# Half of the scan's turns of values and scaled queries as TensorE transposes, and the order of the steps redrawn

## The edit

In `keys`, for the backward direction (d = 1) the value is turned by `transpose` and the scaled query by a matmul with the identity; for the forward direction (d = 0) it is the other way round. Source, destination and identity are the same in either form. Beside this, all four lists of steps are written anew: the same steps in another order. Among other things, the steps `low_rank 1`, `key_square 1` and `key_norm 1` no longer stand beside the projection but at the start of `PLAN`, and the VectorE's `sub 0` steps 9 to 30 stand behind tile 14 instead of between the tiles.

```diff
--- before.py
+++ after.py
@@ -352,51 +352,48 @@
 
         PLAN = """
-            decay 1 0 / gram 0 1 / key_norm 1 1 / decay 1 1 / mix 1 / keys 0 1 / turn 0 / off 0 / kk 1 0 / kk 1 1 / init 0 / factors 1 0 /
-            factors 1 1 / xloc 0 1 / merge_a 0 / merge_b 0 / key_square 2 0 / operands 1 0 / operands 1 1 / gram 0 0 / keys 0 0 / diag 1 / wqx 0 1 /
-            bonus 1 / sub 1 1-3 / gram 0 2 / key_norm 2 0 / sub 1 4-5 / keys 0 2 / sub 1 6 / mr 0 1 / sub 1 7 / xloc 0 0 / key_square 2 1 / sub 1 8 /
-            low_rank 2 0 0 / sub 1 9 / xloc 0 2 / sub 1 10 / chain 0 2 / low_rank 2 1 0 / wqx 0 0 / sub 1 11-12 / decay 2 0 / wqx 0 2 / sub 1 13 /
-            keys 0 3 / mr 0 0 / gram 0 3 / keys 0 4 / gram 0 4 / sub 1 14 / xloc 0 3 / chain 0 0 / sub 1 15 / chain 0 3 / mr 0 2 / sub 1 16 /
-            wqx 0 3 / low_rank 2 0 1 / decay 2 1 / sub 1 17 / chain 0 1 / chain 0 4 / sub 1 18 / xloc 0 4 / key_norm 2 1 / sub 1 19-20 / wqx 0 4 /
...
-            chain 3 5 / chain 3 6 / state_out 3 / chain 3 7 / y 3 2 / head_gain 2 / mr 3 4 / head_bias 2 / y 3 3 / chain 3 8 / head_bonus 2 /
-            head_stats 3 / y 3 1 / y 3 4 / head_centre 3 / head_scale 3 / head_gain 3 / head_bias 3 / head_bonus 3
+            gram 0 1 / low_rank 1 0 0 / low_rank 1 1 0 / decay 1 0 / low_rank 1 0 1 / decay 1 1 / keys 0 1 / gram 0 0 / key_square 1 0 /
+            key_norm 1 0 / low_rank 1 1 1 / key_square 1 1 / key_norm 1 1 / xloc 0 1 / keys 0 0 / mix 1 / xloc 0 0 / init 0 / factors 1 0 / turn 0 /
+            off 0 / factors 1 1 / merge_a 0 / kk 1 0 / kk 1 1 / merge_b 0 / operands 1 0 / operands 1 1 / gram 0 2 / gram 0 3 / diag 1 / wqx 0 1 /
+            keys 0 2 / bonus 1 / sub 1 1-6 / xloc 0 2 / sub 1 7-9 / low_rank 2 0 0 / mr 0 1 / sub 1 10-12 / wqx 0 0 / keys 0 3 / mr 0 0 /
+            sub 1 13-14 / wqx 0 2 / chain 0 2 / gram 0 4 / low_rank 2 1 0 / sub 1 15 / chain 0 0 / chain 0 3 / sub 1 16-18 / low_rank 2 0 1 /
+            key_square 2 0 / keys 0 4 / xloc 0 3 / sub 1 19 / mr 0 2 / chain 0 1 / decay 2 0 / wqx 0 3 / decay 2 1 / low_rank 2 1 1 / chain 0 4 /
+            xloc 0 4 / sub 1 20 / key_square 2 1 / mr 0 3 / sub 1 21 / wqx 0 4 / chain 0 5 / sub 1 22-23 / y 0 0 / key_norm 2 0 / key_norm 2 1 /
...
+            head_gain 2 / chain 3 7 / head_bias 2 / y 3 2 / y 3 3 / chain 3 8 / head_bonus 2 / y 3 1 / y 3 4 / head_stats 3 / state_out 3 /
+            head_centre 3 / head_scale 3 / head_gain 3 / head_bias 3 / head_bonus 3
         """
         PE_BESIDE = """
-            proj 11 0-2 / low_rank 0 0 0 / proj 11 3-5 / low_rank 0 1 0 / proj 11 6 / low_rank 0 0 1 / proj 11 7 / low_rank 0 1 1 / ada 10 /
-            proj 12 0 / key_norm 0 0 / key_norm 0 1 / proj 12 1-7 / proj 13 0-3 / diag 0 / proj 13 4 / bonus 0 / proj 13 5 / low_rank 1 0 0 /
-            proj 13 6-7 / low_rank 1 1 0 / key_square 1 0 / key_square 1 1 / ada 11 / proj 14 0-5 / low_rank 1 0 1 / proj 14 6-7 / low_rank 1 1 1 /
-            key_norm 1 0
+            proj 11 0-4 / low_rank 0 0 0 / proj 11 5-6 / low_rank 0 1 0 / proj 11 7 / ada 10 / proj 12 0-1 / low_rank 0 0 1 / proj 12 2-3 /
+            low_rank 0 1 1 / proj 12 4-5 / key_norm 0 0 / proj 12 6-7 / key_norm 0 1 / proj 13 0-6 / diag 0 / proj 13 7 / ada 11 / proj 14 0-3 /
+            bonus 0 / proj 14 4-7
         """
         ACT_BESIDE = """
-            key_norm 0 0 / low_rank 0 0 0 / key_square 0 0 / kk 0 0 / low_rank 0 1 0 / low_rank 0 0 1 / key_square 0 1 / tile 11 / low_rank 0 1 1 /
-            key_norm 0 1 / factors 0 0 / mix 0 / diag 0 / factors 0 1 / decay 0 0 / tile 12 / key_norm 1 0 / kk 0 1 / decay 0 1 / bonus 0 /
-            operands 0 0 / key_square 1 0 / operands 0 1 / low_rank 1 0 0 / low_rank 1 1 0 / tile 13 / low_rank 1 0 1 / tile 14 / low_rank 1 1 1 /
-            key_square 1 1
+            low_rank 0 0 0 / low_rank 0 1 0 / key_square 0 0 / tile 11 / decay 0 0 / low_rank 0 0 1 / key_square 0 1 / decay 0 1 / low_rank 0 1 1 /
+            tile 12 / key_norm 0 0 / key_norm 0 1 / mix 0 / factors 0 0 / kk 0 0 / factors 0 1 / tile 13 / kk 0 1 / operands 0 0 / operands 0 1 /
+            diag 0 / bonus 0 / tile 14
         """
         DVE_BESIDE = """
-            decay 0 0 / low_rank 1 0 0 / decay 0 1 / key_norm 0 0 / tile 11 / key_norm 0 1 / kk 0 0 / operands 0 0 / kk 0 1 / operands 0 1 /
-            bonus 0 / diag 0 / sub 0 1-9 / low_rank 1 1 0 / sub 0 10-17 / key_square 1 0 / sub 0 18 / tile 12 / sub 0 19-22 / key_square 1 1 /
-            sub 0 23-26 / tile 13 / sub 0 27-28 / key_norm 1 0 / low_rank 1 0 1 / sub 0 29 / tile 14 / sub 0 30 / low_rank 1 1 1
+            decay 0 0 / tile 11 / decay 0 1 / key_norm 0 0 / key_norm 0 1 / tile 12 / kk 0 0 / kk 0 1 / operands 0 0 / operands 0 1 / tile 13 /
+            diag 0 / bonus 0 / sub 0 1-8 / tile 14 / sub 0 9-30
         """
 
 
@@ -1124,8 +1121,14 @@
                     for i in range(2):
                         for d in range(2):
                             cc = ccols(chunk_of(d, 2 * q + i))
-                            T_.matmul(temp(st)[VRows[d], 512 + i * P:512 + (i + 1) * P], rkvT[:, 2, m, cc], ident[:, :], start=True, stop=True)
-                            x = T_.matmul(temp(st)[URows[d], 768 + i * P:768 + (i + 1) * P], qr[m % 2][:, d, 0, cc], ident[:, :], start=True, stop=True)
+                            vo, qo = temp(st)[VRows[d], 512 + i * P:512 + (i + 1) * P], temp(st)[URows[d], 768 + i * P:768 + (i + 1) * P]
+                            v_, q_ = rkvT[:, 2, m, cc], qr[m % 2][:, d, 0, cc]
+                            if d:
+                                T_.transpose(vo, v_, ident[:, :])
+                                x = T_.matmul(qo, q_, ident[:, :], start=True, stop=True)
+                            else:
+                                T_.matmul(vo, v_, ident[:, :], start=True, stop=True)
+                                x = T_.transpose(qo, q_, ident[:, :])
                     x.then_inc(*up("keys_T", (m, q)))
                 elif k == "xloc":
                     _, m, q = st
```

More of the change, by code:

```diff
@@ L359, in build @@
-            keys 0 3 / mr 0 0 / gram 0 3 / keys 0 4 / gram 0 4 / sub 1 14 / xloc 0 3 / chain 0 0 / sub 1 15 / chain 0 3 / mr 0 2 / sub 1 16 /
-            wqx 0 3 / low_rank 2 0 1 / decay 2 1 / sub 1 17 / chain 0 1 / chain 0 4 / sub 1 18 / xloc 0 4 / key_norm 2 1 / sub 1 19-20 / wqx 0 4 /
-            sub 1 21 / mr 0 3 / sub 1 22 / low_rank 2 1 1 / mix 2 / sub 1 23 / chain 0 5 / mr 0 4 / state_out 0 / sub 1 24 / factors 2 0 /
-            chain 0 6 / sub 1 25-26 / y 0 0 / chain 0 7 / sub 1 27 / factors 2 1 / y 0 2 / kk 2 0 / sub 1 28 / chain 0 8 / y 0 3 / sub 1 29 / y 0 1 /
@@ L363, in build @@
[L363 to L378, removed]
@@ L379, in build @@
-            gram 3 3 / keys 3 3 / mr 3 0 / head_scale 1 / wqx 3 2 / chain 3 2 / xloc 3 3 / chain 3 0 / head_gain 1 / keys 3 4 / head_bias 1 /
-            mr 3 2 / chain 3 3 / wqx 3 3 / gram 3 4 / head_scale 2 / chain 3 1 / y 3 0 / chain 3 4 / head_bonus 1 / xloc 3 4 / mr 3 3 / wqx 3 4 /
-            chain 3 5 / chain 3 6 / state_out 3 / chain 3 7 / y 3 2 / head_gain 2 / mr 3 4 / head_bias 2 / y 3 3 / chain 3 8 / head_bonus 2 /
-            head_stats 3 / y 3 1 / y 3 4 / head_centre 3 / head_scale 3 / head_gain 3 / head_bias 3 / head_bonus 3
+            gram 0 1 / low_rank 1 0 0 / low_rank 1 1 0 / decay 1 0 / low_rank 1 0 1 / decay 1 1 / keys 0 1 / gram 0 0 / key_square 1 0 /
@@ new lines, in build @@
+            key_square 2 0 / keys 0 4 / xloc 0 3 / sub 1 19 / mr 0 2 / chain 0 1 / decay 2 0 / wqx 0 3 / decay 2 1 / low_rank 2 1 1 / chain 0 4 /
+            xloc 0 4 / sub 1 20 / key_square 2 1 / mr 0 3 / sub 1 21 / wqx 0 4 / chain 0 5 / sub 1 22-23 / y 0 0 / key_norm 2 0 / key_norm 2 1 /
+            chain 0 6 / sub 1 24 / mr 0 4 / chain 0 7 / mix 2 / sub 1 25-27 / y 0 2 / state_out 0 / chain 0 8 / kk 2 0 / factors 2 0 / y 0 3 /
+            sub 1 28 / y 0 1 / y 0 4 / sub 1 29 / factors 2 1 / sub 1 30 / kk 2 1 / turn 1 / gram 1 1 / keys 1 1 / operands 2 0 / off 1 / xloc 1 1 /
@@ new lines, in build @@
+            gram 1 0 / merge_a 1 / operands 2 1 / head_stats 0 / gram 1 2 / merge_b 1 / head_centre 0 / diag 2 / init 1 / keys 1 0 / wqx 1 1 /
+            xloc 1 0 / bonus 2 / sub 2 1-7 / mr 1 1 / keys 1 2 / sub 2 8 / gram 1 3 / sub 2 9 / wqx 1 0 / low_rank 3 0 0 / sub 2 10-11 /
+            low_rank 3 1 0 / sub 2 12 / decay 3 0 / keys 1 3 / low_rank 3 0 1 / mr 1 0 / key_square 3 0 / sub 2 13 / chain 1 2 / xloc 1 2 /
+            gram 1 4 / sub 2 14-15 / low_rank 3 1 1 / chain 1 0 / chain 1 3 / sub 2 16 / wqx 1 2 / decay 3 1 / sub 2 17 / xloc 1 3 / keys 1 4 /
@@ new lines, in build @@
+            key_square 3 1 / mr 1 2 / wqx 1 3 / chain 1 1 / sub 2 18-19 / chain 1 4 / key_norm 3 0 / mr 1 3 / key_norm 3 1 / chain 1 5 / sub 2 20 /
+            xloc 1 4 / sub 2 21 / chain 1 6 / sub 2 22 / wqx 1 4 / state_out 1 / sub 2 23-24 / head_scale 0 / mix 3 / chain 1 7 / sub 2 25 / y 1 0 /
```

(14 more changed lines are left out.)

## The computation

```python
def _rwkv7_scan(s0, r, decay, kt, v, kk, a, reverse):
    def step(s, inp):
        r_t, w_t, k_t, v_t, kk_t, a_t = inp
        s_kk = jnp.einsum('bhvk,bhk->bhv', s, kk_t)
        s = (s * w_t[:, :, None, :]
             - s_kk[..., None] * (kk_t * a_t)[:, :, None, :]
             + v_t[..., None] * k_t[:, :, None, :])
        return s, jnp.einsum('bhvk,bhk->bhv', s, r_t)
    s, ys = lax.scan(step, s0.astype(jnp.float32), xs, reverse=reverse)

def _token_mixers(h, s0, grid_w, lp):
    p = h @ lp['w_in']                      # 1024 -> 2944 columns, three groups
...
    for d in (0, 1):                        # forward and backward scan, 8 heads of 64
        s_d, y_d = _rwkv7_scan(s0[:, d], heads(r), heads(decay), heads(kt), heads(v), kk, heads(a), reverse=(d == 1))
    y = _head_norm(ys[0] + ys[1], lp['lnx_g'], lp['lnx_b'])
...
    out = jnp.concatenate([ya, yb, yc], axis=-1) @ lp['w_out']

def _layer(x, mod, s0, grid_w, lp):
    x = x + gt1 * mix                       # mix: _token_mixers of adaLN(RMSNorm(x))
    x = x + gt2 * _moe(h, lp)               # 16 experts, top 2
```

## Baseline

| | |
|---|---|
| time, median of 3 | 941.76 us (932.32 to 942.02) |
| the profiled execution | 936.33 us, span 934.5 us |
| TensorE busy | 791.0 us (85%), 7510 matmuls |
| TensorE weight loads busy | 488.0 us (52%) |
| VectorE busy | 492.0 us (53%) |
| ScalarE busy | 267.2 us (29%) |
| DMA | 145.33 MB |

### One profiled run, no edit

The page is one execution under the profiler, slowest core; times in us unless marked ns, Lnnn a source line. Parts: engine busy times, 40 slices in busy tenths (PEclk is TensorE's granted clock), DMA queues, the critical chain, the costliest instruction groups (busy, mean ns, idle before and its releaser), DMA issues. The chain is left out here.

```text
span 934.5 us, 18114 instructions
## 1 busy us (share of the span) xinstructions
PE 791.0 (85%) x7510; PEld 488.0 (52%) x7510; DVE 492.0 (53%) x1072; ACT 267.2 (29%) x564; POOL 94.4 (10%) x110
## 2 busy tenths in 40 slices
PE   2889999999997689789788989997279999999940
PEld 1544555656554567677676854555234444444410
DVE  0221089954289868969988654343613333333322
ACT  1241113134653636644744511121010000000003
POOL 4000000000000000000000000000033333333120
PEclk9899999999999679969899999998579999999985
DMA  9872055072130000100000086112279999999747
GB/s 344 317 233 90 1 181 180 2 269 75 37 131 23 2 2 3 32 2 2 9 3 10 12 338 222 79 65 94 80 280 375 358 349 366 355 357 358 243 96 248
DMA packets 42362, 145.33 MB, mean 156 GB/s; under 512 B 6031, under 2 KB 8598, under 8 KB 37398
## 3 DMA queue, kind: packets, MB, share of 16 engines
q0 software_dynamic: 10368, 75.50, 23.6%
q1 hardware_dynamic: 31668, 68.56, 20.3%
q10 hardware_dynamic: 242, 0.08, 0.0%
HBM read 125.22 MB, written 19.43 MB: 155 GB/s over the span
## 5 line engine op out<-in xcount | busy, mean ns | idle before, releaser
L694 PE MATMUL banks<-arena 128*128 128x512 f32 x304 | 155.6, 594 | 0.0
L1939 PE MATMUL banks<-arena 128*128 128x512 f32 x288 | 128.7, 600 | 1.1 <-ACT arena L1563 1.1
L693 PEld LDWEIGHTS banks<-arena 128*128 128x128 f32 x304 | 56.4, 190 | 68.7 <-issue 68.5
L1939 PEld LDWEIGHTS banks<-arena 128*128 128x128 f32 x288 | 55.3, 193 | 70.8 <-issue 69.2
L1962 PE MATMUL banks<-arena 128*128 128x512 f32 x144 | 65.1, 595 | 1.6 <-DVEq L1379 1.6
L1811 DVE TENSOR_TENSOR arena<-arena,banks 128x256 f32<-128x256 f32 x18 | 7.6, 420 | 110.9 <-ACT arena L1569 105.0
L693 PE MATMUL banks<-arena 128*128 128x128 f32 x304 | 59.9, 279 | 0.0
L1569 ACT ACTIVATE arena<-banks 128x256 f32<-128x256 f32 x18 | 6.9, 385 | 180.1 <-PE banks L1939 180.1
L551 DVE SCALAR_TENSOR_TENSOR arena<-arena 128x640 f32<-128x640 f32 x60 | 48.6, 877 | 0.0
L694 PEld LDWEIGHTS banks<-arena 128*128 128x128 f32 x304 | 46.2, 192 | 0.0
L2273 PE MATMUL banks<-arena 128*128 128x512 f32 x80 | 38.6, 639 | 7.8 <-ACT arena L211 6.2
(11 more groups left out here) (348 smaller groups left out, 1412.9 us busy)
## 6 DMA issues: line engine op xcount, KB each, us to landing
arena<-in_ada_w_dram SPq DMA_DIRECT2D x11, 2048.0 KB, 9.2
arena<-in_w_in_dram SPq DMA_DIRECT2D x5, 2048.0 KB, 9.8
arena<-modulations SPq DMA_DIRECT2D x8, 512.0 KB, 7.6
sum_rows<-arena SPq DMA_DIRECT2D x5, 512.0 KB, 2.6
h_rows<-arena SPq DMA_DIRECT2D x5, 512.0 KB, 3.6
arena<-sum_rows SPq DMA_DIRECT2D x5, 512.0 KB, 6.1
out_dram<-arena SPq DMA_DIRECT2D x5, 512.0 KB, 2.7
arena<-in_ada_w_dram SPq DMA_DIRECT2D x2, 1024.0 KB, 16.5
```

The costliest lines, as they stand in the source:

```text
L693: T_.matmul(ctx_[:, 0:P], w, h1T[:, k, 0:P], start=(k == 0), stop=(k == KD - 1))
L694: x = T_.matmul(lat[:, :], w, h1T[:, k, P:T], start=(k == 0), stop=(k == KD - 1))
L1939: x = T_.matmul(ps[2 + s][:, :], hT[:, s, c, :], wgu[:, s, c, :], start=(c == 0), stop=(c == KD - 1))
```

## A guess before measuring

The prediction took TensorE and VectorE, waiting for each other in turn in the scan, to set the time, TensorE a little more. It summed 941.8 - 4 (turns) - 3 (moved low-rank work) = 935 us, range 923 to 950.

## Timing with the edit

New time over old: 1.0333, so slower.

| | before | after |
|---|---|---|
| time, median of 5 | 941.25 us (932.32 to 942.02) | 973.07 us (961.86 to 974.31) |
| ratio | | 1.0333, 95% interval 1.026 to 1.0407 |
| span of the profiled execution | 934.5 us | 969.3 us |
| TensorE busy | 791.0 us, 7510 matmuls | 815.3 us, 7430 matmuls |
| VectorE busy | 492.0 us | 494.3 us |

What follows compares the result with a forecast made beforehand.

Steps and rivals of the forecast that it cites:

- six instructions in a row replace eight: Turns in `keys`, each array half: a quarter less time, 0.48 us a slow step, 0.29 the other, 6 to 9 us.
- about half of TensorE's time in the turns counts: Turns in the scan: with serial sub steps beside them, half of the 6 to 9 us saving counted, 4 us.
- The way in which it could end on the other side: Turns: transpose and product not side by side, 21 us over 20 steps, about 952 us; slower by over 1% 0.19.
- Both step prices: Turns without overlap: slow step 2.96 us, 1.05 more than before; faster steps at half of that.
- The fast step it read: Turns in the step after the pace doubles at 412.8: eight pairs take 1.15 us, 0.14 each.
- moving low-rank work to where TensorE is idle gains 3 us: Second pair's low-rank and key-norm work, from the projection to about 300 us, TensorE half idle: 3 us, low certainty.
- only moved: VectorE's work under the new order: moved only, with no term of its own in the sum.
- the new order elsewhere gives or takes several us: Rest of the scan: the new order could give or take several us more; not in the sum.
- The prediction's picture of the scan: Scan, 360 to 545 us: TensorE busy 160.77 of 185 us, VectorE 152.93, waiting for each other in turn.

## Review

### Why the prediction was wrong

The forecast was 935 us, a gain of 6; the kernel takes 973.07 us, 3.3% more than before. The main cause is two losses that add: the transposes among the products, 19 us, and new lists at the start of the scan, with which TensorE stands still for 21.28 us instead of 6.18, a loss of 23 to 30 us, of which the new order of the rest gives back 11 to 18. The times of the four combinations, all with products unless said: old start and old rest 941.45 us, new start alone 964.87, new rest alone 923.98, both 953.46; with half the turns as transposes 960.63 in the old order and 973.07 in the new one.

**That six instructions in a row replace eight.** The prediction counted four product instructions and two transposes for each half of the array, a quarter less time. This step failed, twice. First, it took all values for one half and all scaled queries for the other, as the description of the kernel before has it. The slices `VRows` and `URows` say otherwise: the value goes to partitions 64 to 127 for d = 0 and to 0 to 63 for d = 1, the query the other way round. The transposes are the value for d = 1 and the query for d = 0, so all four of a step go to the lower half and all eight product instructions to the upper. Even with full overlap nothing would have been gained. Second, there is no overlap. At the full clock a step of `keys` measured, from the first product to the next step:

| turns of a step | instructions | changes between the kinds | us a step | kernel, us | before, measured beside it |
|---|---|---|---|---|---|
| eight products, halves mixed (before) | 16 | 0 | 1.02 | 941.45 | |
| eight products, halves apart | 16 | 0 | 1.51 | 945.01 | 940.0 |
| four products, four transposes (the change's turns) | 12 | 4 | 1.98 | 960.63 | 941.45 |
| the same, strictly in turn | 12 | 7 | 2.37 | 970.36 | 940.0 |

The last two rows differ by three changes and 0.39 us, 0.13 us for each change. Products that follow each other in one half start 0.11 us apart; with both halves in use a pair starts every 0.11 us. So, as an estimate from these rows, of the 0.96 us more 0.53 is the four changes between the kinds; the other 0.43 is the lost overlap, less the four instructions saved. The Trainium skill, "TensorEngine Tiling (Array Packing)", sections "Restrictions" and "Key Properties", states that column tiling and the transpose mode of fp32 data exclude each other and that changing the tiling mode drains the engine. By these two rules a 64-column fp32 transpose would leave the tiled mode and each change would cost a drain; the trace agrees, with starts that never coincide, 0.13 us a change, and a 64-column transpose that is followed by a full one after 0.14 us where a product comes only after 0.23, though no run here shows the engine's mode itself. The Trainium skill's "Perfetto Trace Analysis", section "Transposes", advises a transpose over a standard matmul for every logical transpose; here the measurement differs, 19 us slower, and decides.

**That about half of TensorE's time in the turns counts.** The prediction let half of the saving arrive, for the waits beside it. For this cost the share was too low: 0.96 us times 20 is 19.2 us, and the kernel lost 19.2 us with these turns alone and 19.6 in the new order. Added up over the 20 steps as they ran, some at the lower clock where a step took 3.42 us against 1.91, TensorE's turns took 21.5 and 19.5 us more, so little or nothing was absorbed. With the halves apart it was otherwise: TensorE's turns took 10.9 us more, and 5.0 us arrived; why only half did is open.

**The way in which it could end on the other side.** The prediction named it, that a transpose and a product do not run side by side, and put the kernel at about 952 us then, 10 above before, too little, with too small a chance (0.19 for any slowdown over 1%). The mechanism is the one that happened, at 19 us. Both step prices lacked the cost of the changes: for a slow step 1.05 us more was forecast and 1.5 measured, for a step at the full clock half of that, 0.5, and 0.96 measured. The 952 us also needs nearly all steps to be slow: two thirds of its 21 us are 14 us if all 20 steps are slow and 7 if all are fast, but 15 of the 20 steps of before ran wholly at the full clock. The fast step it read, 1.15 us, lay partly at the lower level; at the full clock it is 1.02.

**That moving low-rank work to where TensorE is idle gains 3 us.** For the new start as a whole this failed in sign. The prediction asked whether TensorE had room at 300 us and not what VectorE would do there; that VectorE's work is "only moved" was put at nothing. The new list puts 22 of the serial `sub` steps (of 30) of the first pair of heads behind the last tile and so ahead of the memset that TensorE waits for, while the steps that used to be done between them (`low_rank`, `key_square`, `key_norm` of the second pair) now come behind it. The memset starts at 321.36 us instead of 304.33, TensorE is busy for 0.88 us of the 20 from 300 us instead of 9.89, and from the memset to the turn of the first inverse VectorE's list takes 348.43 - 321.36 = 27.1 us instead of 311.83 - 304.33 = 7.5. At that turn the profiled run is 36.6 us behind, at the first addition of the output projection 35.0, at the end 34.8. That these agree is chance: behind the turn the transposes still cost and the new order of the rest gives back about as much. With the old lists beside the projection put back the kernel takes 923.98 us in place of 953.46; with only these lists new it takes 964.87 in place of 941.45. Which of the moves within the lists weighs most, the `sub` steps or the seven steps of the second pair, was not separated. Nor was the clock: its granted mean over the span fell from 0.924 to 0.906, and to 0.904 with the new order and products alone. With levels of 0.50 and 1.00 that is an estimate of 142 us at the lower level before and 182 after (twice what is missing to 1, times the span), part of it in the idle time itself.

**That the new order elsewhere gives or takes several us.** It gives 17.5 us with the old start (941.45 to 923.98) and 11.4 with the new one (964.87 to 953.46). That gain was real, and larger than the text allowed for. Where in the scan it arises is not shown.

The prediction's picture of the scan, two engines in turns with little slack, stands in the main: the cost of the transposes came through almost in full, and the start lists, with which the handover to TensorE came 17 us later, cost more than those 17 us. The smaller loss with the halves apart came through by half.

### What to carry to other kernels

Where small products of different halves of the array run together, replacing some of them by fp32 transposes takes the overlap away and adds a cost at every change of kind; price such a turn by the distance of the starts, not by the duration of one instruction, and check from the slices which half each one writes. Before moving work "into idle time" of one engine, follow the in-order list of the engine that releases it: here new start lists, which put a serial chain of 22 small steps ahead of a handover, cost 23 to 30 us. And time a rewritten order and a rewritten instruction apart: here one part of the change, the new order of the rest, was worth 11 to 18 us and was buried under the others.

### What the runs showed of the hardware

A product with the identity in 64 columns and a 64-column fp32 transpose have records of nearly the same length (medians of 273 and 298 ns), yet as pairs in two halves the products take 0.064 us for each instruction (1.02 us for 16), and mixed with transposes 0.165 (1.98 for 12). A change between a 64-column product and a 64-column fp32 transpose costs 0.13 us (2.37 us a step with seven changes, 1.98 with four); from a 64-column transpose to a 128-column one the distance stays at 0.14 us, as between two 64-column transposes. Two groups of products that were issued one behind the other, each for one half, still ran partly together: 1.51 us for 16 instructions, 0.094 each, where products of one half in a row start 0.11 us apart.
